# A two-block network on one core: four places re-ordered, the last three residual additions given to transfers

### Which function is being tuned?

```
for l in 0, 1:                       # first block
    h = rms_norm(x, norm1_g[l]); proj = h @ w_in[l]            # 1024 x 2816
    ya = spatial_gating(...); yb = multiscale_pool(...); yc = retention(...)
    x = x + concat(ya, yb, yc) @ w_out[l]
    x = x + conv_ffn(rms_norm(x, norm2_g[l]), w_up[l], ..., w_down[l])
x = rms_norm(x, final_g)
h = modulate(rms_norm(x, pre_norm_mix_2), sh1, sc1)            # second block
x = x + (1 + g1) * rms_norm(hybrid_mixer(h, ...), post_norm_mix_2)
h = modulate(rms_norm(x, pre_norm_mlp_2), sh2, sc2)
y = square(relu(h @ w_ff1)) @ w_ff2
return x + (1 + g2) * rms_norm(y, post_norm_mlp_2)
```

### What does the change do?

- Border after layer 1. ScalarE converts slab B2 + 1 after `highs` and no longer at the end of the layer's loop, whose last round is written out for this. A Sqrt of one constant column is placed ahead of the Squares, so that its table is loaded there.
- Border between the layers. ScalarE converts slab 2 of layer 1 between the fourth and the fifth Square, and VectorE makes its low half between the third and the fourth addition.
- First pair. In layer 1 slabs 1 and 2 are computed by `slab_tm_pair`, the first token tile apart (one slab after the other), the other three together; the norm's sum comes after the second tile. ScalarE evacuates both slabs at the end of the pair.
- Last stage. VectorE only adds, multiplies by the gain row and takes the reciprocal. For t = 0, 1, 2 ScalarE scales `fin` in place (`scale_out`), and POOL issues a transfer of two tiles (512 KB) that adds `fin` to x; each waits until the one before has landed. SP's stores of these tokens wait for the transfers. Token 3 is finished by VectorE as before.
- The semaphore `crow_loaded` is merged into `tables_loaded`.

```diff
@@ sync @@
             for o in range(KT):
                 b = half_of(o)
-                sp.wait_ge(x2_ready, 2 * KT + o + 1)
+                if o < 6:
+                    sp.wait_ge(tail_added, 16 * (o // 2 + 1))
+                else:
+                    sp.wait_ge(x2_ready, 2 * KT + o - 6 + 1)
                 sp.dma_start(yout[:, b, :], x[:, b, :]).then_inc(stored, 16)
@@ gpsimd @@
+            for t in range(NT - 1):
+                pool.wait_ge(fin_scaled, scaled_from + 2 * t + 2)
+                if t:
+                    pool.wait_ge(tail_added, 16 * t)
+                pool.dma_start(x[:, t:t + NT + 1:NT, :], fin[:, 2 * t:2 * t + 2, :], accum_op=ALU.add).then_inc(tail_added, 16)
@@ tensor @@
-            def slab_tm_pair(n, s, b0, between):
+            def slab_tm_pair(n, s, b0, between, apart=()):
-                pe.wait_ge(*split(n + 1))
                 for i in range(NT):
+                    for c in range(2) if i in apart else ():
+                        pe.wait_ge(*split(n + c))
+                        for kt in range(KT):
+                            w = slice(kt * GRP, (kt + 1) * GRP)
+                            last = product(ps[:, b0 + i, c * GRP:(c + 1) * GRP], ..., wh[:, s + c, w], wl[:, s + c, w], kt == 0, kt == KT - 1)
+                    if i not in apart:
+                        pe.wait_ge(*split(n + 1))
+                        ...
-                for c in (0, 1, 2, 3, 4, 5, 6, 7, 9, 10):
+                for c in (0, 1, 2, 3, 4, 5, 6, 7, 9, 10) if l == 0 else (0, 1, 3, 4, 5, 6, 7, 9, 10):
                     if c >= 3:
-                        evacuated(c - 3)
+                        evacuated(2 if l and c == 4 else c - 3)
-                    if c == 7:
+                    if l and c == 1:
+                        slab_tm_pair(n0 + c, c % RING, 2 * (c % 3), between=first_norm_sum, apart=(0,))
+                    elif c == 7:
@@ scalar @@
-                high(n0 + 2, 2, n3)
+                if l == 0:
+                    high(n0 + 2, 2, n3)
...
-                evacuate_tokens(1)
+                if l == 0:
+                    evacuate_tokens(1)
+                else:
+                    used(n0 + 2)
+                    for c, dst, f in ((0, va, ACT.Gelu_apprx_tanh), (1, xb, ACT.Copy)):
+                        for i in range(NT):
+                            last = act.activation(dst[:, i, :], ps[:, 2 + i, c * GRP:(c + 1) * GRP], f, scale=rtok[:, i:i + 1])
+                        last.then_inc(tm_evac, 1)
+                    ahead(1, n0, n3)
...
-                with act.Fori(0, (NG - 1) // 2) as it:
+                def groups(it, late=False):
...
-                        used(base + c + 2)
-                        ahead(c + 2, base, thirds)
+                        if not (late and v):
+                            used(base + c + 2)
+                            ahead(c + 2, base, thirds)
+                with act.Fori(0, (NG - 1) // 2 - l) as it:
+                    groups(it)
+                if l:
+                    groups((NG - 1) // 2 - 1, late=True)
...
-                    for i in range(KT):
+                    for i in range(4):
                         square(l * 2 + 2, i, sqb, x, th=l * 2 + 2)
+                    high(LAYER_SLABS + 2, 2, LAYER_SLABS // RING)
+                    for i in range(4, KT):
+                        square(l * 2 + 2, i, sqb, x, th=l * 2 + 2)
+            act.activation(inv_tok[:, 5, 0:1], eps[:, :], ACT.Sqrt)
...
             highs(0, 0, 0)
+            high(B2 + 1, (B2 + 1) % RING, (B2 + 1) // RING)
...
+            def scale_out(t):
+                act.wait_ge(yi_ready, NT + t + 1)
+                act.wait_ge(yg_ready, KT + 2 * t + 2)
+                for o in (2 * t, 2 * t + 1):
+                    act.activation(fin[:, o, :], fin[:, o, :], ACT.Copy, scale=tn[:, 3, 4 + t:5 + t]).then_inc(fin_scaled, 1)
             for t in range(NT):
                 act.wait_ge(y2_added, ADDS + JOINS + 2 * t + 1)
                 act.activation(sqb2[:, 0, :], joined(2 * t), ACT.Square, ...)
+                if t:
+                    scale_out(t - 1)
@@ vector @@
-                    for i in range(1, KT):
+                    for i in range(1, 4):
                         add_square(l * 2 + 2, l * 2 + 2, i, sqb)
                     low_slab(n0 + LAYER_SLABS + 2, (LAYER_SLABS + 2) % RING)
+                    for i in range(4, KT):
+                        add_square(l * 2 + 2, l * 2 + 2, i, sqb)
...
-                last_out(o)
+                last_add(o)
                 if o and o % 2 == 0:
-                    finish_token(o // 2 - 1)
-            finish_token(3)
+                    inverse_norm(o // 2 - 1)
+                gained(o)
+            inverse_norm(NT - 1)
+            dve.wait_ge(yi_ready, 2 * NT)
+            dve.wait_ge(yg_ready, 2 * KT)
+            for o in (KT - 2, KT - 1):
+                dve.scalar_tensor_tensor(x[:, half_of(o), :], fin[:, o, :], tn[:, 3, 4 + NT - 1:4 + NT], x[:, half_of(o), :], ALU.mult, ALU.add)\
+                   .then_inc(x2_ready, 1)
```

More of the change, by code:

```diff
@@ L399, in build @@
         stored = sem("stored")
+        fin_scaled, scaled_from = first_hi, KT + PIECES - 1
+        tail_added = sem("tail_added")
         block = ctx.enter_context(nc.Block())
@@ L629, in slab_tm @@
                 last.then_inc(slab_used, 1)
-            def slab_tm_pair(n, s, b0, between):
-                pe.wait_ge(*split(n + 1))
+            def slab_tm_pair(n, s, b0, between, apart=()):
                 for i in range(NT):
[L635 to L638, removed]
+                    for c in range(2) if i in apart else ():
+                        pe.wait_ge(*split(n + c))
+                        for kt in range(KT):
+                            w = slice(kt * GRP, (kt + 1) * GRP)
+                            last = product(ps[:, b0 + i, c * GRP:(c + 1) * GRP], xh[:, kt, tokens(i)], xl[:, kt, tokens(i)],
+                                           wh[:, s + c, w], wl[:, s + c, w], kt == 0, kt == KT - 1)
+                    if i not in apart:
+                        pe.wait_ge(*split(n + 1))
+                        for kt in range(KT):
+                            w = slice(kt * GRP, (kt + 1) * GRP)
+                            last = product(bank(b0 + i).rearrange("p (c n) -> p c n", c=2), xh[:, kt, tokens(i)], xl[:, kt, tokens(i)],
+                                           wh[:, s:s + 2, w], wl[:, s:s + 2, w], kt == 0, kt == KT - 1)
                     if i == 1:
@@ L709, in _ @@
                         slab_tm(n0 + c, c % RING, 2 * (c % 3), first=c == 1 and l == 0)
[L710 to L714, removed]
+                    if l == 0 and c == 1:
+                        first_norm_sum()
+                    if c == 2 - l:
                         pe.wait_ge(rstd_ready, l * 2 + 1)
@@ L1268, in _ @@
                 act.dma_start(dst, src).then_inc(tables_loaded, 16)
-            act.dma_start(crow[:, :], crow_in).then_inc(crow_loaded, 16)
+            act.dma_start(crow[:, :], crow_in).then_inc(tables_loaded, 16)
             for l in range(LAYERS):
@@ L1288, in _ @@
                 last.then_inc(u_ready, 1)
-                ahead(1, n0, n3)
+                if l == 0:
+                    ahead(1, n0, n3)
                 act.wait_ge(rt_done, l + 1)
@@ L1315, in _ @@
                     used(n0 + c)
-                    if c == 2:
+                    if c == 2 and l == 0:
                         evacuate_tokens(c)
@@ L2676, in last_out, with gained, inverse_norm @@
                 dve.tensor_tensor(joined(o), joined(o), bank((2, 3, 4, 5, 0, 1, 2, 3)[o]), ALU.add).then_inc(y2_added, 1)
+            def gained(o):
                 dve.wait_ge(y2_added, ADDS + JOINS + o + 1)
                 dve.tensor_tensor(fin[:, o, :], joined(o), g3row[:, (o % 2) * S:(o % 2 + 1) * S], ALU.mult).then_inc(yg_ready, 1)
-            def finish_token(t):
+            def inverse_norm(t):
                 dve.wait_ge(ysd_ready, NT + t + 1)
                 dve.reciprocal(tn[:, 3, 4 + t:5 + t], tn[:, 2, 4 + t:5 + t]).then_inc(yi_ready, 1)
-                dve.wait_ge(yi_ready, NT + t + 1)
-                dve.wait_ge(yg_ready, KT + 2 * t + 2)
-                for o in (2 * t, 2 * t + 1):
-                    dve.scalar_tensor_tensor(x[:, half_of(o), :], fin[:, o, :], tn[:, 3, 4 + t:5 + t], x[:, half_of(o), :], ALU.mult, ALU.add)\
-                       .then_inc(x2_ready, 1)
             dve.wait_ge(row_moved, 64)
```

17 lines of the change are left out of this document (10 added, 7 removed).

### What does the profiler show before the change?

The page is one execution under the profiler, slowest core; times in us unless marked ns, Lnnn a source line. Parts: engine busy times, 40 slices in busy tenths (PEclk is TensorE's granted clock), DMA queues, the critical chain, the costliest instruction groups (busy, mean ns, idle before and its releaser), DMA issues.

```text
span 1727.7 us, 22592 instructions
## 1 busy us (share of the span) xinstructions
PE 1710.8 (99%) x8572; PEld 1397.2 (81%) x8572; DVE 1259.8 (73%) x1778; ACT 769.0 (45%) x1047; POOL 14.0 (1%) x7
## 2 busy tenths in 40 slices
PE   9999999999999999999999999999999999999998
PEld 8887888888888988788888888788766888888886
DVE  6377786886887646877787687766589568777778
ACT  6424443333333513454233333445787464544442
POOL 0000000000000000000000000000100200000000
PEclk9999999999999999999999999999999999999999
DMA  7330434334333233133433433253310223222321
GB/s 281 123 122 25 137 109 145 121 121 146 121 121 121 98 121 99 53 131 123 146 121 121 146 121 120 99 178 144 98 38 2 76 109 108 98 97 99 118 101 49
DMA packets 33352, 194.75 MB, mean 113 GB/s; under 512 B 5760, under 2 KB 7168, under 8 KB 11264
## 3 DMA queue, kind: packets, MB, share of 16 engines
q1 hardware_dynamic: 24656, 156.77, 26.4%
q10 hardware_dynamic: 8624, 36.98, 6.5%
HBM read 186.91 MB, written 2.11 MB: 109 GB/s over the span
## 4 chain that ended last, share of the span: by engine, by line
PE 94%; DVE 3%; issue 1%; ACT 1%; DMA 1%; SPq 0%; DVEq 0%; ACTq 0%; PEldq 0%
PE ps L581 29%; PE ps L582 29%; PE ps L583 29%; PE ps L1014 1%; PE ps L748 1%; PE ps L766 1%; PE ps L996 1%; PE ps L1032 1%; PE ps L651 1%; DMA raw<-in_weights 1%; DVE acc L2666 1%; PE ps L776 0%; PE ps L932 0%; DMA x<-in_xin 0%; DVE pb L2450 0%
## 5 line engine op out<-in xcount | busy, mean ns | idle before, releaser
L581 PE MATMUL ps<-xh,wh 128*128 128x512 f32 x1440 | 564.7, 392 | 3.3 <-DVE xl L1886 1.8
L583 PE MATMUL ps<-xh,wl 128*128 128x512 f32 x1440 | 560.6, 389 | 0.0
L582 PE MATMUL ps<-xl,wh 128*128 128x512 f32 x1440 | 560.4, 389 | 0.0
L1198 ACT ACTIVATE wh<-raw 128x2048 fp32r<-128x2048 f32 x128 | 244.5, 1913 | 299.7 <-DMA raw<-in_weights 293.2
L581 PEld LDWEIGHTS ps<-xh,wh 128*128 128x128 f32 x1440 | 270.3, 188 | 64.6 <-issue 8.1
L583 PEld LDWEIGHTS ps<-xh,wl 128*128 128x128 f32 x1440 | 270.3, 188 | 56.6
L582 PEld LDWEIGHTS ps<-xl,wh 128*128 128x128 f32 x1440 | 270.4, 188 | 56.4 <-issue 1.2
L1922 DVE TENSOR_TENSOR wl<-raw,wh 128x2048 fp32r<-128x2048 f32 x110 | 251.6, 2288 | 83.6 <-ACT wh L1198 83.5
L1436 ACT ACTIVATE cv<-upb,prm 128x512 f32<-128x512 f32 x88 | 67.0, 810 | 223.9 <-DVE upb L2127 223.9
L1910 DVE CUSTOM_DVE_ANT_0 adab<-adab,crow 128x1024 f32<-128x1024 f32 x44 | 52.2, 1223 | 131.1 <-DMA adab<-in_ada 131.1
L581 PE MATMUL ps<-wh,xh 128*128 128x256 f32 (+1 forms) x288 | 96.9, 336 | 0.0
(11 more groups left out here) (332 smaller groups left out, 2424.8 us busy)
## 6 DMA issues: line engine op xcount, KB each, us to landing
raw<-in_weights SPq DMA_DIRECT2D x129, 1024.0 KB, 4.9
adab<-in_ada ACTq DMA_DIRECT2D x22, 1024.0 KB, 4.9
both<-in_weights SPq DMA_DIRECT2D x7, 2048.0 KB, 7.8
t<-in_cst ACTq DMA_DIRECT2D x1, 2696.0 KB, 9.1
x<-in_xin SPq DMA_DIRECT2D x8, 256.0 KB, 5.6
turned<-q ACTq DMA_DIRECT2D x8, 256.0 KB, 4.1
turned<-k ACTq DMA_DIRECT2D x8, 256.0 KB, 4.1
adab_tail<-in_ada ACTq DMA_DIRECT2D x2, 1024.0 KB, 9.0
```

What stands on the lines that cost most here:

```text
L581: pe.matmul(out, w_hi, m_hi, start=start, stop=False)
L582: pe.matmul(out, w_hi, m_lo, start=False, stop=False)
L583: return pe.matmul(out, w_lo, m_hi, start=False, stop=stop)
L1198: act.activation(wh[:, s, :], raw[:, s, :], ACT.Copy).then_inc(hi_made, 1)
```

### How fast was the old version?

| | |
|---|---|
| median of 3 runs | 1729.42 us |
| profiled execution | 1729.49 us |
| its span | 1727.7 us |
| mean granted clock of TensorE | 0.998 |
| TensorE busy | 1710.8 us, 99% |
| VectorE busy | 1259.8 us, 73% |
| ScalarE busy | 769.0 us, 45% |
| GpSimd busy | 14.0 us, 1% |

### What was expected?

TensorE, busy 99% of the span, was taken as the bound, leaving its gaps, streamed columns and the tail. Border -2.45, pair -0.45 and tail +2.8 gave -0.1 us: forecast 1729.3 us, range 1725.2 to 1734.5.

### What happened to the run time?

Change in run time: +0.22%.

The changed kernel takes 1732.92 us (median of 15 runs, 1732.31 to 1735.36) against 1729.19 us (15 runs of the kernel before on the same chip, 1728.68 to 1730.27). The ratio is 1.0022, 95% interval 1.0015 to 1.0028. So it is slower, by about 3.7 us, where no telling change was forecast. The sign is that of the second rival, slow transfers in a chain.

The account below looks back on a forecast made before the run.

Parts of the forecast that it names:

- the second rival: Last stage: the transfers are slow and stand in a chain; from 5.2 us each, over by 3.5 us; chance 0.22.
- Border after layer 1, -2.45 us: After the second layer: moving the conversion and loading the Sqrt table early frees TensorE's last bank at 1121.64, not 1124.10.
- the replay: Border after layer 1: VectorE's order recomputed with its rows' durations; addition 7 ends at 1121.59 instead of 1124.05, without waits.
- The covers: Slack after the borders: 1.9 us before project(1) needs its moved conversion, 2.2 us before slab 4 is wanted.
- the third rival: Borders: late project(1) low half or slab 4 loses the 2.45 us again; time 1731.7 us, chance 0.06.
- Pair, -0.45 us: Layer 1, slabs 1 and 2: wide matmuls save 0.94 us, against a 0.4 us wait and 0.1 for refilling.
- Tail by VectorE, -2.4 us: Last stage: VectorE, relieved of six scalings, starts the last token's first scaling at 1721.4 in place of 1723.81.
- Tail by the transfers, +2.8 us: Last stage: three chained adding transfers, then four stores; end = 1718.5 + 3L, 1730.5 on the old clock.
- L: Last stage: time from issue to landing of a 512 KB adding transfer, taken as 4.0 us.
- D: Last stage: end of the third transfer, 1713.2 + 3L + 0.7 if L is above 3; 0.7 for stores sharing the engines.
- The sum: Whole kernel: -2.45 - 0.45 + 2.8 = -0.1 us on a span of 1727.7; forecast 1729.3 us, no telling change.
- The slow rival: Last stage: slow chained transfers, each microsecond counting three times; with 6.0 us each, time 1735.3 us; chance 0.22.

Follow-up runs that it names:

- the last stage alone: The kernel before with only the changed last stage (new scalings, chained adding transfers and stores): 1736.9 us, ratio 1.0041.
- the plain copies: The changed kernel with its three chained transfers copying fin over x without adding: 1730.38 us, ratio 1.0005.
- half the bytes: The changed kernel with one tile (256 KB) in each chained adding transfer in place of two: 1729.84 us, ratio 1.0002.
- the additions into DRAM: The changed kernel with x of tokens 0 to 2 stored early and unchained transfers adding fin onto the output in DRAM: 1726.28 us, ratio 0.9982.

### Why was the prediction wrong, step by step?

- **Border after layer 1, -2.45 us:** right in mechanism and nearly in size, -2.87 measured, in the trace of after and in the version with it alone. VectorE has no wait there, as the replay said. The missing 0.4 stand at three places: the replay gave a guard and the addition behind it 0.78 us, and the rows have 0.66, for the 0.15 us of a guard overlap with what stands around it. The kernel before's own stretch was 533.55 us in the trace with the last stage alone, so the gain is 2.6 to 2.9. The covers held: no wait on a raw slab or at project(1) took it back, so the third rival is out.
- **Pair, -0.45 us:** -0.57 measured. The wait behind `wl` came where it was forecast, but cost 0.3 us and not 0.5. Over the other executions with the pair the gain is 0.36 to 0.56, once 0.08, so the size is right in the mean.
- **Tail by VectorE, -2.4 us:** the last scaling did start 2.4 us sooner after the last matmul, but it isn't on the path.
- **Tail by the transfers, +2.8 us: this step failed, in the size of L.** The form, the end at 18.5 + 3L after 1700, was right: with L = 5.1 it gives +6.1, and the trace shows +6.9 (15.52 us from the last matmul's start to the end of the span in place of 8.66). L = 4.0 was 1.3 fixed plus 1 MB at 380 GB/s. The second term was right in size, since an adding transfer goes at half the rate, 190 GB/s. The fixed 1.3 us came from an SP store; a transfer issued by GpSimd had 2.3 to 2.9. That is 3 x 1.1 = 3.3 of the 4.1 us by which the tail was off. Of the other 0.8, 0.6 are in the links: between the landing and the next issue 0.55 to 0.58 us pass, twice, and the middle transfer took 5.3; together 1.3 us, where D had 0.7. Another 0.2 is the first issue, at 1713.4 on the old clock where D starts from 1713.2, the end of the scaling.
- **The sum:** with the measured terms, -2.87 - 0.57 + 6.86 is +3.4 us, 1732.8 on the median of 1729.42; measured 1732.92.
- The slow rival had its price right (from L = 5.2 over by 3.5 us) and a chance of 0.22. I had taken the value nearest to a row of another queue, and the one row of a slow transfer, 10.2 us for 256 KB, was dismissed as having company. The measured time lies inside the range, but that range had room for both signs; the outcome that came, slower, had 0.22 against 0.78.
- The Trainium skill (DMA: Bandwidth & Descriptors, Anatomy of one DMA) had 2.0 us fixed for GpSimd's path, nearer than my 1.3: its fixed part with my 1 MB at 380 GB/s would have made L 4.8, an estimate. Its own 3.2 us for a plain copy of 512 KB is below the 3.7 to 4.9 measured.

That the chain sets the end is shown by the version without it, the halved rate by the plain copies, and the size of the fixed part by these and half the bytes. That the stores behind the transfers matter is shown by the additions into DRAM, against the version without the chain. Why the fixed part is 1.1 us larger than that of a store stays open: the stores go from SBUF to DRAM by SP, the transfers from SBUF to SBUF by GpSimd, and no run issued a plain copy within SBUF from SP, which would tell the queue from the destination.

### What carries over to other kernels?

Work taken off an engine at the end of a kernel pays only if whatever now does it ends earlier too: count from the new producer through the transfer to the last store behind it, in every link, and bound a transfer on a queue that hasn't run in the trace by a fixed part larger than that of a store. Where a result is only added to something, store that something early and let the addition go to the output, so that nothing queues behind it. At a border, look for the one long operation that waits for a load in front of short ones that others need, and move it before tuning anything else; the table load moved ahead while that operation still stood in front cost 0.4 us here. And before a row of a list of waits is put down to a change, look up at what time it stands and whether the kernel before has it.

### What did the runs show of the hardware?

- An adding transfer SBUF to SBUF of 512 KB took 5.1 us from issue to landing, at 190 GB/s written; a plain one 4.0 us at 390 (each the first of its chain). With DRAM as destination, issued 2.9 and 3.4 us apart, three took 5.9, 6.1 and 6.3 us.
- GpSimd was busy 1.2 to 1.3 us with the issue of an adding transfer of 512 KB within SBUF, 1.1 to 1.2 into DRAM, 0.7 to 0.85 with a plain one.
- An addition of 128x512 on GpSimd took 1.57 us on average (1.26 to 1.76) and stretched VectorE's operations with two inputs in SBUF from 0.69 to between 0.95 and 1.30 us; those that read PSUM kept 0.67 to 0.69.
- One execution had TensorE's granted clock at its lower level (0.50, 1.2 GHz) for some 3.4 us, from about 12 us on, after TensorE had stood still for 1.86 us. Its matmuls of 512 columns started 0.43 us apart there and not 0.23, which is about 1.4 of the 2.35 us that it stayed behind.
